# Longer runs for the expert weights, quartered output weights and a reordered router in a hybrid layer with 32 experts

### Which function is being tuned?

```python
x = x + hybrid_mixer(rmsnorm(x, norm1_scale), ...)     # ends in merged @ w_out, 1024 x 1024
xn = rmsnorm(x, norm2_scale)
top_vals, top_idx = lax.top_k(xn @ router_w + router_b, 4)
gates = jax.nn.softmax(top_vals, axis=-1)
# for every expert e, on its tokens tok:
h = x_pad[tok] @ w1[e] + b1[e]          # w1[e]: 1024 x 2048, 8 MB
y = clamped_swiglu(h) @ w2[e] + b2[e]   # w2[e]: 1024 x 1024, 4 MB
acc = acc.at[tok].add(y * g)
# out = rmsnorm(x + acc, final_norm_scale)
```

### What does the change do?

- In pairs 3 to 13, w1 comes in four pieces of 4 MB. Each fills two neighbouring slots, with 32 KB in a row for each partition instead of 16 KB. w2 stays in pieces of 2 MB. Slots are chosen by a small greedy program.
- A partition holds rows 4p to 4p+3 of each half of w1 instead of rows 2p and 2p+1 of each quarter, in all pairs.
- `w_out` comes in four pieces of 1 MB, each in the first half of a slot, with its high part in the second half. A slot is released after its quarter; before, the two chunks were released after each half of the product.
- The first pair has no scatters, no adding of them, and no zero fills for them. Its w2 comes in pieces of 8 KB runs, released one by one.
- The router: two transposes and the first biases change places in TensorE's order, the counting product is closed in one place, half of the gather for tokens 0 to 127 moves ahead of the biases, and two products for `xn2` move from VectorE to GpSimd.

```diff
-FIRST_SLOT_OF = [(10, 6, 8, 5, 7, 2, 0, 3, 1, 4, 9)[n % DEPTH] for n in range(EP * PAIR_CHUNKS)]
+FREED = (10, 6, 8, 5, 7, 2, 0, 3, 1, 4, 9)
+LONG_FROM, LONG_TO = 3, 14
+def first_round_pieces():
+    pieces = []
+    for i in range(EP):
+        if LONG_FROM <= i < LONG_TO:
+            pieces += [(i, js) for js in ((0, 2), (1, 3), (4, 6), (5, 7), (8,), (9,), (10,), (11,))]
+        else:
+            pieces += [(i, (j,)) for j in range(PAIR_CHUNKS)]
+    held = {slot: (-1, n) for n, slot in enumerate(FREED)}
...
+    for i, js in pieces:
+        choices = [(u,) for u in range(DEPTH)] if len(js) == 1 else [(u, u + 1) for u in range(DEPTH - 1) if u != R - 1]
+        slots = min(choices, key=lambda us: (max(held[u] for u in us), min(held[u] for u in us)))
...
+            def load_long(s, j, i):
+                dst = ring[:, s:s + 2, :].rearrange("p a b -> p (a b)") if s < R else \
+                    arena[:, 2 * s - 8:2 * s - 4, :].rearrange("p a b -> p (a b)")
+                first = 4 * P * (j // 4)
+                sp_.dma_start(dst.rearrange("p (e n) -> p e n", e=1),
+                              moe_w1[0, bass.ds(i * 2 + j % 2, 1), first:first + 4 * P, :]
+                              .rearrange("e (p k) n -> p e (k n)", k=4)).then_inc(slot_full[s], 16)
             def first_load(n):
-                i, j = divmod(n, PAIR_CHUNKS)
-                if n >= DEPTH:
-                    wait_used(*divmod(n - DEPTH, PAIR_CHUNKS))
-                if (i == 0 and j < FINE_TO) or (i == EP - 1 and j >= FINE_FROM):
+                i, js = PIECES[n]
+                j, s = js[0], FIRST_SLOT_OF[i, js[0]]
+                for g, old in HELD_BY[n]:
+                    if g >= 0:
+                        wait_used(g, old)
+                if len(js) == 2:
+                    load_long(s, j, i)
+                elif (i == 0 and (j < FINE_TO or j >= W1_CHUNKS)) or (i == EP - 1 and j >= FINE_FROM):
...
+            def load_out(q):
+                sp_.dma_start(ring[:, OUT_UNITS[q], 0:2 * D].rearrange("p (k n) -> p k n", k=2),
+                              w_out[0][q * 2 * P:(q + 1) * 2 * P, :].rearrange("(k p) n -> p k n", p=P)) \
+                   .then_inc(out_in[q], 16)
+            wait_mix_chunk_used(sp_, CH_AP + 1)
+            load_out(0)
+            next_expert_load(5)
+            wait_mix_chunk_used(sp_, CH_RP)
+            load_out(1)
+            load_out(2)
             wait_mix_chunk_used(sp_, CH_RP + 1)
+            load_out(3)
             next_expert_load(6)
-            wait_mix_chunk_used(sp_, CH_O)
-            next_expert_load(8)
-            wait_mix_chunk_used(sp_, CH_O + 1)
-            next_expert_load(EP * PAIR_CHUNKS)
+            for q, until in ((0, 7), (1, 8), (2, 9), (3, len(PIECES))):
...
+                next_expert_load(until)
...
+            for h in range(2):
...
+                pl.tensor_tensor(xn2[:, 1, h * NB:(h + 1) * NB], xs[:, 1, h * NB:(h + 1) * NB],
+                                 n2b[:, h * NB:(h + 1) * NB], ALU.mult).then_inc(product_ready, 1)
...
             logits(0, 0)
             logits(0, 1)
+            transposed2(1, 0)
             transposed2(1, 1)
-            pe.wait_ge(bias_ready, 1)
-            pe.wait_ge(bias_rows_ready, 4)
-            first_biases((0, 1))
             logits(1, 0)
...
             logits(1, 1)
-            pe.wait_ge(pos0_read, 1)
-            mm(bank[7][:, E:2 * E], ones[:], mask[:, 0, :], start=True, stop=False)
+            pe.wait_ge(bias_ready, 1)
+            pe.wait_ge(bias_rows_ready, 4)
+            first_biases((0, 1))
...
-                        if k == 1:
-                            pe.wait_ge(scatter_empty, 3 * r + 3)
+                        if k == 1 and first_pair:
+                            pe.wait_ge(g_free[1], a1)
+                            pe.sem_inc(g_full[0], 2)
+                            pe.sem_inc(g_full[1], 2)
+                        if k == 1 and not first_pair:
...
                             scatter(0, (a0, a1), g * 2 + 1 + 1)
-                        if k == 2:
+                        if k == 2 and not first_pair:
                             scatter(1, (a0, a1), None)
...
             x1(1, 1)
-            xn2_product(0)
+            choose(0)
             dve.wait_ge(square_by_scalar, 2)
             mean_square(1)
-            xn2_product(1)
-            choose(0)
```

More of the change, by code:

```diff
@@ L82 @@
 SLOT_OF = [(5, 7, 2, 6, 0, 3, 1, 4)[n % SLOTS] for n in range(TWO)]
-FIRST_SLOT_OF = [(10, 6, 8, 5, 7, 2, 0, 3, 1, 4, 9)[n % DEPTH] for n in range(EP * PAIR_CHUNKS)]
+FREED = (10, 6, 8, 5, 7, 2, 0, 3, 1, 4, 9)
[8 more added lines that the diff above has]
+    held = {slot: (-1, n) for n, slot in enumerate(FREED)}
+    slot_of, signal_of, fills, held_by = {}, {}, {}, []
+    count = dict.fromkeys(FREED, 0)
+    for i, js in pieces:
+        choices = [(u,) for u in range(DEPTH)] if len(js) == 1 else [(u, u + 1) for u in range(DEPTH - 1) if u != R - 1]
+        slots = min(choices, key=lambda us: (max(held[u] for u in us), min(held[u] for u in us)))
+        held_by.append([held[u] for u in slots])
+        count[slots[0]] += 1
+        for u, j in zip(slots, js):
+            held[u] = (i, j)
+            slot_of[i, j], signal_of[i, j], fills[i, j] = u, slots[0], count[slots[0]]
+    return pieces, slot_of, signal_of, fills, held_by, count
+PIECES, FIRST_SLOT_OF, FIRST_SIGNAL_OF, FIRST_FILLS, HELD_BY, FIRST_COUNT = first_round_pieces()
 U_XNT, U_X, U_Q, U_K, U_V, U_Y, U_AP, U_RP, U_O, U_XNT2 = 0, 4, 8, 12, 16, 20, 32, 36, 40, 44
@@ L118, in build @@
         xnH = place("xnH", LOW_X * SLOT + SLOT // 2, [P, DC, T])
+        OUT_UNITS = (0, 3, 1, 4)
+        out_low = [place(f"out_low{q}", u * SLOT, [P, 2, D]) for q, u in enumerate(OUT_UNITS)]
+        out_high = [place(f"out_high{q}", u * SLOT + 2 * D, [P, 2, D]) for q, u in enumerate(OUT_UNITS)]
         ring = sb("ring", [P, R, SLOT])
@@ L178, in build @@
         y_whole = row(3)[:, NB:2 * NB]
-        fnb = ring[:, 2, 0:D]
+        fnb = ring[:, 5, 0:D]
         ident = sb("ident", [P, P])
@@ L252, in build @@
         logits_full, pos_full = sem("logits_full"), sem("pos_full")
-        out_half = sem("out_half")
+        out_used = sem("out_used")
+        out_in = [sem(f"out{q}_in") for q in range(4)]
         hidden_full, y_full = sem("hidden_full"), sem("y_full")
@@ L291, in rows_of @@
         def rows_of(k):
-            first = k // 2 * 2 * P + k % 2
-            return slice(first, first + 2 * P - 1, 2)
+            first = k // 4 * 4 * P + k % 4
+            return slice(first, first + 4 * P - 3, 4)
         def use(n):
@@ L300, in wait_mix_chunk_used @@
         def wait_mix_chunk_used(eng, n):
[L303 to L306, removed]
+            b, before_ = use(U_X + 2 * n + 1)
             eng.wait_ge(full[b], before_ + 1)
         def wait_mix_half_used(eng, n, h):
-            if CH_V <= n < CH_V + 2 or n >= CH_O - 2:
+            if CH_V <= n < CH_V + 2:
                 wait_mix_chunk_used(eng, n)
@@ L329, in slot_number @@
         def slot_number(r, i, odd, j):
-            return FIRST_SLOT_OF[i * PAIR_CHUNKS + j] if isinstance(r, int) else SLOT_OF[odd * PAIR_CHUNKS + j]
+            return FIRST_SLOT_OF[i, j] if isinstance(r, int) else SLOT_OF[odd * PAIR_CHUNKS + j]
         def slot(n):
@@ L347, in half_cols @@
             return slice(u % 2 * 2 * P, (u % 2 + 1) * 2 * P)
[L349 to L355, removed]
         HALF_CHUNKS = 2 * MIX_CHUNKS
@@ L411, in load @@
                 if j < W1_CHUNKS:
-                    first = 2 * P * (j // 2)
+                    first = 4 * P * (j // 4)
                     sp_.dma_start(dst.rearrange("p (e n) -> p e n", e=1),
-                                  moe_w1[0, bass.ds(i * 2 + j % 2, 1), first:first + 2 * P, :]
-                                  .rearrange("e (p k) n -> p e (k n)", k=2)).then_inc(slot_full[s], 16)
+                                  moe_w1[0, bass.ds(i * 2 + j % 2, 1), first:first + 4 * P, :]
+                                  .rearrange("e (p h k) n -> p e h (k n)", h=2, k=2)[:, :, j // 2 % 2, :]) \
+                       .then_inc(slot_full[s], 16)
                     return
@@ L425, in load_fine @@
                 if j < W1_CHUNKS:
-                    first = 2 * P * (j // 2)
-                    src = moe_w1[0, bass.ds(i * 2, 2), first:first + 2 * P, :].rearrange("e (p k) n -> p e k n", k=2)
+                    first = 4 * P * (j // 4)
+                    src = moe_w1[0, bass.ds(i * 2, 2), first:first + 4 * P, :].rearrange("e (p k) n -> p e k n", k=4)
                 else:
@@ L431, in load_fine @@
                         .rearrange("e (p a k) n -> p e a (k n)", a=2, k=2)
-                sp_.dma_start(dst, src[:, :, j % 2, :]).then_inc(slot_full[s], 16)
+                row_ = j % 4 if j < W1_CHUNKS else j % 2
+                sp_.dma_start(dst, src[:, :, row_, :]).then_inc(slot_full[s], 16)
             def wait_used(g, j):
```

(129 more changed lines are left out.)

27 lines of the change are left out of this document (15 added, 12 removed).

### What does the profiler show before the change?

One profiled execution on the slowest core, in us unless ns is written; L12 is line 12 of the kernel. 1 busy time (PEld: TensorE's weight loads), 2 busy tenths in 40 slices (PEclk: granted clock), 3 DMA queues, 4 the chain that ended last, 5 costly groups with the idle time before them and its releaser, 6 DMA issues.

```text
span 1208.0 us, 14573 instructions
## 1 busy us (share of the span) xinstructions
PE 1130.1 (94%) x6038; PEld 602.7 (50%) x6038; DVE 392.3 (32%) x679; ACT 272.0 (23%) x459; POOL 77.7 (6%) x71
## 2 busy tenths in 40 slices
PE   8999999999999999998988989989898989798997
PEld 6998999996434344343434343434343434243432
DVE  5997765655221222111111111111111212121212
ACT  6566666333101021010101010101010202020102
POOL 2000014200000000000000000000000000000000
PEclk9999999999999999999999999999999999999999
DMA  8646355779999999999999999999999999999995
GB/s 265 210 140 251 112 196 212 288 266 387 427 419 426 426 426 427 428 426 429 426 429 426 426 427 428 425 426 428 426 428 427 428 427 426 427 428 426 428 421 204
DMA packets 55903, 449.86 MB, mean 372 GB/s; under 512 B 8192, under 2 KB 10336, under 8 KB 29984
## 3 DMA queue, kind: packets, MB, share of 16 engines
q1 hardware_dynamic: 54048, 447.69, 89.8%
q10 hardware_dynamic: 1792, 1.25, 0.4%
HBM read 447.87 MB, written 1.05 MB: 372 GB/s over the span
## 4 chain that ended last, share of the span: by engine, by line
issue 78%; PE 16%; POOL 3%; ACT 1%; DVE 1%; DMA 0%; ACTq 0%; POOLq 0%; DVEq 0%
PE bank L668 4%; PE bank L670 4%; PE bank L669 4%; POOL arena L651 2%; PE bank L1052 1%; PE bank L739 1%; PE bank L781 0%; PE bank L791 0%; DMA arena<-in_norm_scale 0%; PE bank L803 0%; POOL xnL L610 0%; PE bank L776 0%; ACTq L1115 0%; ACT high_w L1145 0%; POOL recL L633 0%
## 5 line engine op out<-in xcount | busy, mean ns | idle before, releaser
L993 PE MATMUL bank<-ring,arena 128*64 128x512 f32 x1184 | 354.5, 608 | 33.3 <-DMA ring<-in_moe_w 22.6
L993 PE MATMUL bank<-arena 128*64 128x512 f32 x864 | 282.1, 609 | 25.3 <-DMA arena<-in_moe_w 13.9
L993 PEld LDWEIGHTS bank<-ring,arena 128*64 128x64 f32 x1184 | 112.0, 140 | 194.9 <-issue 194.9
L993 PEld LDWEIGHTS bank<-arena 128*64 128x64 f32 x864 | 88.8, 140 | 147.8 <-issue 147.4
L1052 PE MATMUL bank<-arena 128*64 128x512 f32 x560 | 161.8, 597 | 0.0
L1052 PE MATMUL bank<-ring,arena 128*64 128x512 f32 x464 | 140.4, 597 | 0.0
L1361 ACT ACTIVATE arena<-arena 128x512 f32<-128x512 f32 x32 | 20.2, 630 | 523.7 <-DVE arena L1810 523.7
L1832 DVE SCALAR_TENSOR_TENSOR yL<-bank,slot_gate,yH 128x512 fp32r<-128x512 f32 x31 | 23.3, 750 | 288.6 <-ACT yH L1376 288.6
L668 PE MATMUL bank<-xnH,high_w 128*128 128x256 f32 x384 | 111.5, 290 | 0.6 <-DVE low_w L1462 0.4
L669 PE MATMUL bank<-xnL,high_w 128*128 128x256 f32 x384 | 108.6, 283 | 0.0
L670 PE MATMUL bank<-xnH,low_w 128*128 128x256 f32 x384 | 108.6, 283 | 0.0
(11 more groups left out here) (252 smaller groups left out, 1096.6 us busy)
## 6 DMA issues: line engine op xcount, KB each, us to landing
ring<-in_moe_w SPq DMA_DIRECT2D x103, 2048.0 KB, 40.6
arena<-in_moe_w SPq DMA_DIRECT2D x89, 2048.0 KB, 40.6
ring<-in_w_in SPq DMA_DIRECT2D x13, 2048.0 KB, 7.9
ring<-in_w_attn_proj SPq DMA_DIRECT2D x2, 2048.0 KB, 8.6
ring<-in_w_rec_proj SPq DMA_DIRECT2D x2, 2048.0 KB, 7.9
ring<-in_w_out SPq DMA_DIRECT2D x2, 2048.0 KB, 10.8
arena<-in_x SPq DMA_DIRECT2D x2, 512.0 KB, 4.5
ring<-in_w_in SPq DMA_DIRECT2D x2, 512.0 KB, 7.1
```

The costliest lines, as they stand in the source:

```text
L993: last = mm(H[b][s, :], xgT[:, k, s], w[e][:, b * NB:(b + 1) * NB], start=False, stop=(k == W1_CHUNKS - 1))
```

### What were the times without the change?

| what | value |
|---|---|
| median of 3 runs | 1210.41 us (1209.57 to 1212.88) |
| profiled execution, its own time | 1209.76 us |
| its span in the profile | 1208.0 us |
| granted TensorE clock, mean | 0.986 |
| PE busy | 1130.1 us, 94% |
| DVE, ACT, POOL busy | 32%, 23%, 6% |
| moved by DMA | 449.86 MB, mean 372 GB/s |
| expert weight pieces | 192 of 2048 KB |

### Faster or slower?

Run time went up by 0.98%.

The changed kernel takes 1222.04 us (median of 4 runs, 1221.8 to 1222.83), against 1210.08 us for the kernel before on the same chip. The ratio is 1.0098, with a 95% interval of 1.0085 to 1.0111: about 12 us slower, where 5 us less had been forecast.

The account below looks back on a forecast made before the run. Transfers were taken to bound the kernel from about 280 us on, so only their rate and gapless start counted. Savings of 3 + 1 + 1 - 0.3, about 5 us, gave 1205.5 us, range 1201 to 1210.

Parts of the forecast that it names:

- the transfers bound the kernel: From about 280 us on: transfers at 427 GB/s set the end; PE waits some 5 us in every 60.
- 32 KB runs: Long w1 pieces, 184.5 MB in 432 us: doubling the run from 16 KB gains 0.7%, about 3 us saved.
- a fixed price for each: Weight transfers: each packet costs about 9 ns whatever its size, from 615 ns for 16 KB and 312 ns for 8 KB.
- The other side: Pairs 3 to 5: long pieces wait for two neighbouring slots, 1.5 to 2 us each for some five; end near 1214 us.
- The router in its new order: Before the first expert product: the reordered router brings PE there sooner, counted as 1 us.
- the two waits of TensorE: Router, before the first expert product: PE idled 1.2 us in two waits; 1 us was counted for the reorder.
- Transfers that start earlier: Before 280 us: quarters fill transfer gaps, but the twelfth piece waits for the first expert product, so most meet an earlier stop.
- Slots released sooner in the first pair: 280 to 340 us, 2.1 us below full rate: sooner releases without the scatters may return 1 us.
- The 0.3 us: First pair: w2 in 8 KB runs gives back 0.3 us of the gain.

### Why was the prediction wrong?

The main cause of the 12 us is a cost that the forecast left out altogether: the gather of the tokens reads every fourth column of the normalised tokens instead of every second, as the new row order of w1 demands, and TensorE's weight loads for it take 329 ns instead of 196. With only this undone, the changed kernel fell from 1222.04 to 1209.15 us; with only this done, the kernel before rose from 1210.06 to 1216.85 us. (In both of these kernels the gather and the weights do not match, so the results are wrong and only the time counts.) The Trainium skill, page "SBUF — State Buffer", section "Door 1: The DMA port swizzle", says that SBUF is read in lines of 16 bytes and that a read runs at full rate while at least two accesses fall in a line. In float32 every second column leaves two in a line and every fourth leaves one, and this trace agrees with that: 196 ns and 329 ns for the same 128 x 128 load. The same section gives a step of four float32 as still free; here it was not, and the measurement decides. That the lines are the reason was not tested beyond these two steps.

The 12 us in one line of measured kernels: 1210.06 us before; 1216.85 with the new gather alone (+6.8); 1215.41 with the rest of the change as well, but short pieces (-1.4); 1222.04 with the long pieces too (+6.6).

Step by step:

- **From about 280 us on the transfers bound the kernel while PE waits some 5 us in every 60, and the new row order of w1 costs nothing.** This is the step that failed. The row order was put at nothing without a reason, and the 5 us were read from one late stretch (PE busy 54.80 us of 60 from 670 to 730 us) and taken for the whole expert phase. The dearer gather takes 116.0 us of PE instead of 60.5 in fifteen pairs, 3.7 us for each, and PE had 58.6 us of waits for weights in all. Those would nearly have paid for it, but they lie late: from 291 to 550 us PE had no wait for weights even in the kernel before (59.64 us busy of 60 from 490 to 550 us). With the new gather alone, PE released the slots later there, and the transfers moved 383 instead of 417 GB/s from 280 to 370 us. That is 7.2 us at 427 GB/s, beside the measured 6.8; in the later pairs the waits took the gather up, and 18.6 us of them were left. In the changed kernel PE had no wait for weights left after 1090 us either, where it had 8.6 us before. The split into early and late pairs is worked out from the profiles; no run separates them.
- **32 KB runs raise the rate by 0.7% and save 3 us.** The mechanism and the size were right, but not in this kernel. With the old gather, the old router order and the seventh piece held back, long pieces took 1206.50 us and short ones 1209.97: 3.5 us saved, 429 GB/s against 427 from 490 to 1090 us. The packets bear out a fixed price for each: the median one took 314 ns with 8 KB, 615 with 16 KB and 1216 with 32 KB, so 13 to 14 ns are fixed, where the forecast had worked out 9. With the new gather long pieces cost 6.6 us (1222.04 against 1215.41 us with short pieces).
- **The other side: long pieces wait for two neighbouring slots, and the queue runs empty while PE lags.** Named with a chance of 0.08 and 1214 us; it happened, but only together with the dearer gather. The transfers fell to 362 GB/s from 400 to 430 us, 4.6 us lost, and stayed at 428 and 430 GB/s there when either the long pieces or the new gather was taken out. A risk was priced alone that depended on a cost that had not been seen.
- **The router in its new order brings TensorE to its first expert product 1 us sooner.** It came 7.6 us later, at 297.33 instead of 289.73 us. The new gather alone delays it by 3.7 us in the kernel before, and by 1.4 us in the changed one (297.33 against 295.90 us), where part of these gathers ran at the half clock. Of the rest, issuing the seventh weight piece one quarter of `w_out` later gave 1.3 us (the router's weights, 128 KB in short rows, then landed in 5.8 us instead of 17.3), and the whole kernel 1.8 us. With the old gather as well, and TensorE's old order in the router, the product came at 293.37 us. The forecast counted the two waits of TensorE that the new order was to remove (1.2 us together). It did not follow who waits for whom in the new order, nor the clock: the granted clock was 1.00 from 280 to 290 us before, and 0.50 (1.2 GHz instead of 2.4) from 285 to 290 us after, behind a wait of 1.51 us. Which of the new waits pulls the clock down stays open, since it fell also with TensorE's old order restored.
- **Transfers that start earlier only meet an earlier stop, as the twelfth piece waits for the first expert product.** Right. All eleven slots were full by about 293 us, and the transfers then stood still until the first piece was used: 3 GB/s from 295 to 300 us.
- **Slots released sooner in the first pair, without its scatters, return 1 us.** From 310 to 340 us the transfers moved 430 instead of 415 GB/s, which is 1 us; the size was right for that stretch. It doesn't show in the time: the kernel that kept this and the quarters of `w_out`, but had short pieces, the old gather, TensorE's old order in the router and the seventh piece held back, took 1209.97 us, the same as before (ratio 0.9999, 0.9990 to 1.0008). Its first expert product came 1.75 us later than before, so the two can have cancelled. The 0.3 us for the first pair's w2 in short runs was not measured by itself.

Had the gather cost nothing more, the time would have been 1209.15 us, no different from before, as the late start took what the rate gave. So without its main error the forecast of 1205.5 us would still have been some 3.6 us low. Holding the seventh piece back and restoring TensorE's old order in the router gave back 2.65 us of these, to 1206.50 us (ratio to the kernel before 0.9965, 0.9952 to 0.9979).

### What carries over to other kernels?

When a change alters the order of data, look for every reader of that order and price its access pattern, not only the transfer that it was made for. Where one unit is the bound, write down the slack of the next one for each stage and not only in the steady state, and hold every added cost against it: here PE had none until 550 us and some 5 us in 60 after that, and a slice step took 3.7 us in each pair. Longer transfers that need more slots at once pay only as long as the consumer keeps ahead of them, so their worth has to be measured with the consumer at its real speed.

### What did the runs show of the hardware?

- A TensorE weight load of 128 x 128 float32 took 196 ns with a step of 2 elements and 329 ns with a step of 4; in the mixer, loads of that shape whose columns lie side by side took 191 to 192 ns. A product behind such a load of the gather took 125 and 243 ns of PE. At the clock of 0.50 the step hardly mattered: 8 gathers took 1.92 us with step 2 and 2.04 us with step 4.
- A transfer of 128 KB in rows of 128 bytes landed in 4.2 us where the weight transfers left a gap, in 5.8 us with one piece beside it held back, and in 17.3 us beside pieces with 16 KB runs on another queue. The Trainium skill, page "DMA: Bandwidth & Descriptors", section "Queues, rings and completion order", says that a DMA engine takes turns between its queues, packet by packet; the three landing times fit that, and no run isolates it.
- Runs of 32 KB, two thirds of the bytes beside 16 KB ones, moved 429 to 430 GB/s in stretches where runs of 16 KB alone moved 427 to 428, and 8 KB about 420. The median packet took 1216, 615 and 314 ns.
- TensorE's granted clock fell to 0.50 from 285 to 290 us after waits of 0.2 to 1.5 us between short products, and stayed at 1.00 in the kernel before with waits of 0.79 and 0.45 us. Two kernels with the same router had 0.50 and 0.66 there. The Trainium skill, page "TensorE: Matmul & The Clock Gate", section "Part 1: The HAM clock gate", says that the clock follows how busy the engine has been; which of these waits mattered no run shows.
